# One looped round of three experts unrolled, and the last three experts loaded in 2 MB pieces

**Profile.** The page is one execution under the profiler, slowest core; times in us unless marked ns, Lnnn a source line. Parts: engine busy times, 40 slices in busy tenths (PEclk is TensorE's granted clock), DMA queues, the critical chain, the costliest instruction groups (busy, mean ns, idle before and its releaser), DMA issues.

```text
span 1378.7 us, 21227 instructions
## 1 busy us (share of the span) xinstructions
PE 1310.4 (95%) x9002; PEld 701.2 (51%) x9002; DVE 361.4 (26%) x872; ACT 275.6 (20%) x502; POOL 29.6 (2%) x64
## 2 busy tenths in 40 slices
PE   8999999999999999999999999999999999999997
PEld 7877878788789533333333333333333333333332
DVE  4337755422346411112111211121111111111211
ACT  2131113422121212112211221112111212111110
POOL 3001100000010000000000000000000000000000
PEclk9999999999999999999999999999999999999999
DMA  9434341112219999999999999999999999999996
GB/s 329 160 123 153 109 140 61 63 63 88 69 32 386 400 418 426 428 423 428 429 434 428 432 427 429 435 431 431 430 426 432 432 432 431 427 429 433 433 425 253
DMA packets 64802, 453.34 MB, mean 329 GB/s; under 512 B 3448, under 2 KB 42444, under 8 KB 46188
## 3 DMA queue, kind: packets, MB, share of 16 engines
q1 hardware_dynamic: 63932, 450.90, 79.3%
q0 software_dynamic: 752, 1.61, 0.4%
q10 hardware_dynamic: 64, 0.02, 0.0%
HBM read 451.46 MB, written 1.05 MB: 328 GB/s over the span
## 4 chain that ended last, share of the span: by engine, by line
PE 68%; DMA 28%; DVE 2%; ACT 2%; issue 1%; SPq 0%; DVEq 0%
DMA arena<-w 27%; PE banks L1826 21%; PE banks L1843 9%; PE banks L961 9%; PE banks L1024 6%; PE banks L959 3%; PE banks L1812 2%; PE banks L1784 2%; PE banks L1274 2%; PE banks L1111 2%; PE banks L1146 2%; PE banks L1853 1%; PE banks L1215 1%; ACT arena L1679 1%; PE banks L1149 1%
## 5 line engine op out<-in xcount | busy, mean ns | idle before, releaser
L1826 PE MATMUL banks<-shared_arena 128*64 128x512 f32 x1376 | 317.4, 609 | 13.0 <-DMA shared_arena<-w 12.2
L1591 DVE TENSOR_TENSOR arena<-banks,arena 128x512 f32<-128x512 f32 x64 | 44.0, 687 | 724.3 <-PE banks L1853 724.3
L1826 PEld LDWEIGHTS banks<-shared_arena 128*64 128x64 f32 x1376 | 96.0, 136 | 225.0 <-issue 203.7
L1843 PE MATMUL banks<-shared_arena 128*64 128x512 f32 x688 | 157.1, 598 | 16.1 <-DVE arena L1565 8.5
L1826 PE MATMUL banks<-arena,shared_arena 128*64 128x512 f32 x672 | 150.7, 595 | 7.3 <-DMA arena<-w 7.3
L1679 ACT ACTIVATE arena<-banks,arena 128x512 f32<-128x512 f32 x64 | 44.0, 687 | 457.8 <-PE banks L1826 455.5
L961 PE MATMUL banks<-arena 128*128 128x256 f32 x480 | 106.0, 382 | 1.1 <-DVE arena L486 1.1
L1826 PEld LDWEIGHTS banks<-arena,shared_arena 128*64 128x64 f32 x672 | 46.4, 137 | 108.6 <-issue 93.6
L961 PEld LDWEIGHTS banks<-arena 128*128 128x128 f32 x480 | 92.0, 192 | 15.7 <-issue 3.1
L1024 PE MATMUL banks<-arena 128*128 128x256 f32 x384 | 96.0, 389 | 0.8 <-ACT shared_arena L850 0.8
L1843 PEld LDWEIGHTS banks<-shared_arena 128*64 128x64 f32 x688 | 48.3, 136 | 92.5 <-issue 81.8
(11 more groups left out here) (329 smaller groups left out, 1101.2 us busy)
## 6 DMA issues: line engine op xcount, KB each, us to landing
shared_arena<-w SPq DMA_DIRECT2D x34, 4096.0 KB, 33.7
shared_arena<-w SPq DMA_DIRECT2D x57, 2048.0 KB, 26.2
arena<-w SPq DMA_DIRECT2D x17, 4096.0 KB, 33.9
arena<-w SPq DMA_DIRECT2D x29, 2048.0 KB, 24.9
arena<-w_in SPq DMA_DIRECT2D x30, 1024.0 KB, 5.2
shared_arena<-w SPq DMA_DIRECT2D x8, 1024.0 KB, 32.9
arena<-w_mem_kv SPq DMA_DIRECT2D x4, 1024.0 KB, 5.0
arena<-w_out SPq DMA_DIRECT2D x4, 1024.0 KB, 5.9
```

The lines of the kernel that those rows point to most:

```text
L1591: tt(cut(g.hb.rearrange("p a n -> p (a n)"), k=8), cut(bank(TURN_BANK[h]), k=8), bias.unsqueeze(2).broadcast_to([P, 8, CAP]), ALU.add).the ...
L1826: ins = mm(bank(H_BANK[h])[CAP * gr:CAP * gr + CAP, :], g.x_cols[:, k, :], w[:, k % 2, h, gr], start=(k == 0), stop=(k == KD - 1))
L1843: ins = mm(bank(Y_BANK)[CAP * gr:CAP * gr + CAP, :], act_of, w[:, kk, 512 * gr:512 * gr + 512], start=(c == W1C and kk == 0), stop=(c == C ...
```

**Timings so far.**

| what | value |
|---|---|
| time, median of 3 runs (lowest, highest) | 1383.36 us (1382.6, 1384.62) |
| profiled execution: its time, its span | 1380.9 us, 1378.7 us |
| busy: PE / DVE / ACT | 1310.4 / 361.4 / 275.6 us |
| mean granted TensorE clock | 0.995 of full speed |
| HBM read over the span | 451.46 MB |
| expert weights: 4 MB loads, 2 MB loads, 1 MB loads | 51, 86, 8 |
| GB/s of the first full slices of expert loads (34.5 us each, from 414 us) | 386, 400, 418, 426 |

**Reference program.**

```python
x = mixer_sublayer(x, mem, ...)
x = x + moe_ffn(rms_norm(x, ln2), w_router, b_router, w1, b1, w2, b2)

def moe_ffn(h, w_router, b_router, w1, b1, w2, b2):
    ...
    top_vals, top_idx = lax.top_k(logits, TOP_K)
    gates = jax.nn.softmax(top_vals, axis=-1)
    ...
    def expert_block(args):
        xb, e = args
        hb = xb @ w1[e] + b1[e]                      # 1024 x 2048
        x_glu = jnp.minimum(hb[:, ::2], SWIGLU_LIMIT)
        x_lin = jnp.clip(hb[:, 1::2], -SWIGLU_LIMIT, SWIGLU_LIMIT)
        act = x_glu * jax.nn.sigmoid(SWIGLU_ALPHA * x_glu) * (x_lin + 1.0)
        return act @ w2[e] + b2[e]                   # 1024 x 1024
```

**Change tried.** The loop ends one round of three experts earlier, and the tail has five experts instead of two. The first two of them are loaded as the group's first two are; the last three in single 2 MB pieces throughout. The last three pieces come as halves as before.

```diff
-LOOPED = E // GROUP
+LOOPED = E // GROUP - 1
 SINGLE = 2
 
 GROUP_LOADS = ((0, 2), (2, 2), (4, 1), (5, 1), (6, 2), (8, 2), (10, 1), (11, 1), (12, 2), (14, 2), (16, 1), (17, 1))
-TAIL_LOADS = ((0, 2), (2, 2), (4, 1), (5, 1), (6, 2), (8, 1), (9, 1), (10, 1), (11, 1))
+TAIL_LOADS = ((0, 2), (2, 2), (4, 1), (5, 1), (6, 2), (8, 2), (10, 1), (11, 1)) + tuple((t, 1) for t in range(12, 30))
```

**Outcome.** New time over old: 0.9977, so close to no change.

| | before | changed |
|---|---|---|
| time, median of 20 runs each | 1382.37 us (1378.26 to 1384.92) | 1378.81 us (1376.96 to 1381.94) |
| ratio to before, 95% interval | | 0.9977 (0.9969 to 0.9986) |
| profiled execution: time, span | 1380.9 us, 1378.7 us | 1378.08 us, 1376.3 us |

The ratio is 3.2 us of 1382.37 (1.9 to 4.3): a little faster, and clear of the noise. Experts are counted from 0 to 31; the change splits loads of experts 29, 30 and 31.

What follows compares the result with a forecast made beforehand. Transfers were taken to set the pace in the expert loop, 29.3 us an expert at 430 GB/s, with TensorE following. Gain 4.6 us less cost 2.3 us gave about 2.3 us faster, 1381.0 us, range 1378.0 to 1384.0.

Steps and rivals of the forecast that it cites:

- The sum: Whole kernel: 4.6 us gained less 2.3 us lost, about 2.3 us faster, 1381.0 us.
- a change within 0.2%: Whole kernel's time: within 0.2% of before, chance 0.48; faster by over 0.2% had 0.42, slower 0.10.
- the expert before it should leave TensorE about as much earlier: Second-to-last expert: also loaded in single pieces, it frees TensorE about 4.9 us earlier, near 1340 us.
- Gain of 4.6 us: Last expert: its first piece lands 4.9 us earlier, so up matmuls end near 1356.5 us instead of 1361.2.
- the forecast's spacing of 4.9 us between pieces: Last expert's later 2 MB pieces: they land 4.9 us apart at 430 GB/s, slower than TensorE's 3.65 us.
- Cost of 2.3 us for slower single loads: Five split pairs, 21 MB: single loads move 3 to 7% less, costing 1.5 to 3.5 us, taken as 2.3.
- The shorter loop "moves nothing": Expert loop: ending it a round earlier does not by itself change the time.
- The way to the other side: Split first-matrix loads: at 386 GB/s the 21 MB take 5.6 us more, about 1384.4 us; no separate chance given.
- One reading: Last expert before the change: TensorE reaches its last matmul 20 us behind the 4 MB load landing at 1344.66 us.

**Why the prediction was right, and which of its terms was mis-sized.**

**The sum.** Forecast was a kernel 2.3 us faster, at 1381.0 us: 4.6 us gained at the last expert, less 2.3 us because small loads would move fewer bytes a second. Measured is 1378.81 us against 1382.37 us over 20 runs each, 3.2 us faster by the ratio (1.9 to 4.3). The time lies in the range of 1378.0 to 1384.0 us, 0.8 us from its fast end. Of the 2.2 us between the forecast time and the measured one, 1.0 us is the base: the forecast started from the median of three runs, 1383.36 us. That the total came this near is in part luck, since both terms were too large and the errors work against each other. The forecast held a change within 0.2% for likeliest (0.48); the measured 0.23% (0.14 to 0.31) lies on that border.

**Main cause: the last two experts' first matrices (w1) arrive in 2 MB instead of 4 MB, so TensorE no longer waits at the start of an expert and runs the end at its own pace.** Splitting only the loads of the last two experts, with the loop as it was, gave the whole gain (ratio 0.9978, 0.9967 to 0.9989); the shorter loop with the old loads gave none (1.0012, 0.9999 to 1.0025). In the kernel before, the loads set a pace of 29.3 us an expert, and TensorE waits 0.8 to 1.1 us for each expert's first pair (two pieces in one 4 MB load). With single pieces it starts on half a pair, finds the next expert's first piece already there, and takes 27.4 to 27.5 us for an expert: it catches up 1.8 us an expert, until it stands right behind the loads. A split pair's first half can also be issued one piece sooner, but that brought no bytes sooner: the DMA engines were busy all the time from 1200 to 1340 us in both kernels (share 1.00). That TensorE must catch up over more than one expert was in the forecast ("the expert before it should leave TensorE about as much earlier"). The runs bear it out: with only the last expert's pair split the gain was 1.3 us in the trace and 1.8 us in time (0 to 3.5).

**Gain of 4.6 us: right for the start of the last expert, too large by its end.** The points of two traces are compared from a common one, the scatter in expert 28 (the matmuls that add the previous expert's output to the tokens), which waits for no split load. From there, the last expert's scatter came 4.5 us sooner in the first profile of the change (83.30 us instead of 87.80) and 3.6 in the second. But TensorE then waited 1.0 and 1.1 us for the last expert's third piece, and in the second profile also 0.8 us for the fourth piece of the expert before. With the forecast's spacing of 4.9 us between pieces, that third piece is due near 1349.5 us on the clock of the trace before; counted from the same scatter it was used at 1350.4 and 1351.5 (1260.58 + 89.86 and + 90.89), and so 3.3 and 2.3 us were left there, the cost of the next point included. With that cost added back the gain was some 2.7 to 4.2 us, by estimate. The same wait is the likely reason that splitting a third expert's loads added nothing that could be measured: with the two pairs of expert 29 put back the kernel took 1379.54 us, against 1378.95 us for the change beside it.

**Cost of 2.3 us for slower single loads: the step that was mis-sized.** The forecast put 2 MB loads at 3 to 7% fewer bytes a second, from two stretches of the trace before: 414 GB/s from 420 to 600 us, and 404 to 418 in the last four full slices of 6 us. Neither shows the rate of single loads. The first stretch contains the start of the expert stage, as the trace of the kernel before shows when it is cut finer (window and its length, busy time of PE, its weight loads, DVE, ACT and POOL with instructions, granted clock, DMA share, GB/s):

```profile
420.00:450.00 30.00, 30.00 (x158) 26.75 (x157) 20.53 (x54) 5.40 (x21) 1.52 (x3) 1.00 1.01 392
450.00:480.00 30.00, 27.70 (x207) 14.85 (x206) 12.06 (x54) 7.20 (x17) 0.00 (x0) 0.89 0.98 398
...
510.00:540.00 30.00, 29.30 (x180) 11.32 (x176) 5.35 (x18) 5.69 (x10) 0.00 (x0) 1.00 1.01 427
```

From 510 us on, still with 2 MB loads alone, it is 427. As for the second stretch, the last 4 MB load lands at 1344.66 us, so the first of the four slices still holds it: there the kernel before moved 404 GB/s and the changed one, by then with single pieces alone, 425. In the two slices from 1344 to 1356 us both kernels have only single pieces and halves left (but for the first 0.7 us in the kernel before), and they move 416 and 418, and 412 and 415: that dip belongs to the end of the stream in both, and what makes it was not tried.

With every pair in the loop and the tail split the stream moved 428 GB/s instead of 430 to 431, and the kernel took 1382.77 us, 3.7 us more than the change for 449 us of stream: 0.8%, or 0.4 us for the 49 us that the change splits. In the change itself the loads still to come can be counted. Here are the DMA queue's rows (packets, MB, share) from 1200 and from 1340 us to the end, before:

```profile
q1 hardware_dynamic: 4407, 70.49, 91.9%
...
q1 hardware_dynamic: 1628, 10.36, 62.8%
```

and changed:

```profile
q1 hardware_dynamic: 5097, 69.50, 91.0%
...
q1 hardware_dynamic: 1612, 9.75, 59.2%
```

The changed execution is 0.99 MB ahead at 1200 us and 0.61 MB ahead at 1340: against the kernel before its stream lost 0.38 MB, 0.9 us (0.42 MB, 1.0 us, in its second profile). Not all of that need be the split: with the shorter loop and the old pairs the stream lost 0.22 MB, 0.5 us, over the same stretch. So the cost was 0.4 to 1.0 us, not 2.3, and the time came out on the range's fast side. The Trainium skill, "DMA: Bandwidth & Descriptors", section "Bandwidth", advises batches of at least 1 MiB for at least 75% of peak, from loads issued by GpSimd. The traces, of loads issued by SyncE, agree as far as they go: both sizes lie above 1 MiB, and 2 MB loads alone moved 428 GB/s, 0.5 to 0.7% less than with pairs.

**The shorter loop "moves nothing": not contradicted.** Alone it measured 1.0012 with an interval from 0.9999 to 1.0025; with the last two experts split, the looped and the unrolled code measured 0.9978 and 0.9977.

**The way to the other side**, a slower kernel because single loads run at 386 GB/s, did not come: that rate too belongs to the first 90 us of the stage, and with all pairs split the stream moved 428.

**One reading is off, without weight in the sum.** The forecast has TensorE reach its last matmul 20 us behind the last expert's first load. That load lands at 1344.66 us; the last down matmuls start at 1367.97 and the last scatter at 1372.34, 23.3 and 27.7 us behind it.

**What to carry to other kernels.**

Where loads set the pace, try large loads in the middle and small ones at the end. Here the gain came from loading the last two stages in the pieces that the compute engine starts on, which let it catch up with the loads. Beginning one stage sooner added nothing that could be measured, and small loads throughout gave the gain back (1382.77 us). Smaller pieces than 2 MB at an expert's start were not tried. A rate for loads of one size must be read from a stretch in which the stage is running steadily, not from an average over its start. When two executions are compared over a few microseconds, measure from the last common event that the change can't reach, and leave the verdict on the total to repeated timings.

**What the runs showed of the hardware that was not expected.**

Near the end the granted clock can fall to half for a few microseconds and take back 1.4 to 1.7 us. In the changed kernel's first profile TensorE had stood idle for 2.0 us ahead of the last scatter, which then took 3.44 us instead of 1.99. The windows around it (window and its length, busy time of PE, weight loads, DVE, ACT and POOL, granted clock, DMA share, GB/s) show the granted clock at 0.86 and then at 0.50 of full speed, 1.2 instead of 2.4 GHz:

```profile
1368.00:1370.00 2.00, 0.94 (x4) 0.66 (x6) 0.00 (x0) 0.00 (x0) 0.00 (x0) 0.86 0.03 8
1370.00:1372.00 2.00, 2.00 (x6) 0.48 (x4) 1.24 (x2) 0.00 (x0) 0.00 (x0) 0.50 0.00 0
```

With all pairs split the same was seen: 1.95 us idle ahead of the last scatter, which then took 3.43 us, at a granted clock of 0.52 from 1376 to 1378 us. In the six other profiles the idle time there was 0.8 to 1.6 us, and the scatter took 1.99. In the second profile of the changed kernel the clock fell during the last expert's first down matmuls instead, which then took 5.35 us instead of 3.65; in the kernel before it stayed at full speed to the last matmul.

The last scatter itself, the first work behind a branch, started 0.14 us after ScalarE's copy in the kernel before and 0.37 to 1.36 us after it in the seven other profiles, with the loop as before and with it unrolled. Each profile has two 16 KB instruction loads there. In all seven the earlier one begins 2.7 to 3.2 us ahead of the scatter (in the changed kernel 1366.1 us for a start at 1369.07), whatever the time since the copy; in the kernel before it begins about 5 us ahead (1367.2 us for 1372.34). This fits a scatter that waits for that load, but no run changed the load alone, so it is not shown.
